# Squares of the RG-LRU decays: products on GpSimd in place of a second exponential on ScalarE

## What was changed

A set of gates has one exponential on ScalarE, which gives the decay itself. Its square is a product on GpSimd, placed in GpSimd's queue one unit behind the gates (`("sq", "g", 1)`). The wait for a free slot of the ring goes to GpSimd with it, and the roots wait for the new semaphore.

```diff
@@ pool_prog
             for part, j, a in merged(("rope", "p", 1), ("qk", "K", 2), ("vg", "G", 2), ("cache", "V", 2), ("xw", "x", 2), ("sw", "s", 2),
-                                     ("gw", "g", 3), ("H", "H", 0)):
+                                     ("gw", "g", 3), ("sq", "g", 1), ("H", "H", 0)):
...
+                elif part == "sq":
+                    for d in dirs_of(a):
+                        k = N_SET * j + SET_NR[(a, d)]
+                        A_, M_ = arr(Abk, Afw, Apr, a, d), root_slot(j, a, d)
+                        e.wait_ge(a_ok, k + 1)
+                        if k >= 8:
+
+                            pj, ps = divmod(k - 8, N_SET)
+                            e.wait_ge(w_ok, N_SET * pj + W_TO[SETS[ps][0]])
+                        e.tensor_tensor(M_, A_, A_, ALU.mult).then_inc(a2_ok, 1)
@@ act_prog
                         e.wait_ge(self_act, v)
-                        if k >= 8:
-
-                            pj, ps = divmod(k - 8, N_SET)
-                            e.wait_ge(w_ok, N_SET * pj + W_TO[SETS[ps][0]])
-                        v = T.mark(e.activation(out=M_, in_=A_, func=AF.Exp, scale=lcon[:, j, 8 + d:9 + d], bias=lcon[:, j, 8 + d:9 + d]))
-                        e.wait_ge(self_act, v)
                         e.activation(out=A_, in_=A_, func=AF.Exp, scale=lcon[:, j, 4 + d:5 + d],
                                      bias=lcon[:, j, 4 + d:5 + d]).then_inc(a_ok, 1)
                 elif part == "R":
-                    e.wait_ge(a_ok, N_SET * j + BATCH[a][-1] + 1)
+                    e.wait_ge(a2_ok, N_SET * j + BATCH[a][-1] + 1)
```

More of the change, by code:

```diff
@@ L531, in build_program @@
         a_ok = sem("a_ok")
+        a2_ok = sem("a2_ok")
         in_ok = sem("in_ok")
@@ L951, in act_prog @@
                         k = N_SET * j + SET_NR[(a, d)]
-                        A_, I_, M_ = arr(Abk, Afw, Apr, a, d), arr(Ibk, Ifw, Ipr, a, d), root_slot(j, a, d)
+                        A_, I_ = arr(Abk, Afw, Apr, a, d), arr(Ibk, Ifw, Ipr, a, d)
                         if a == 8 and j >= 1:
```

## The computation

```python
def lru_coeffs(x, w_r, b_r, w_i, b_i, lam):
    r = jax.nn.sigmoid(jnp.einsum('btnc,ncd->btnd', xr, w_r).reshape(B, T, D) + b_r)
    i = jax.nn.sigmoid(jnp.einsum('btnc,ncd->btnd', xr, w_i).reshape(B, T, D) + b_i)
    log_a = -LRU_C * r.astype(jnp.float32) * jax.nn.softplus(-lam.astype(jnp.float32))
    a = jnp.exp(log_a)
    mult = jnp.sqrt(-jnp.expm1(2.0 * log_a))
    return a, mult * (i * x).astype(jnp.float32)

def sublayer(...):
    ...                                    # norm, input projection, rotary, differential attention
    u = centred_conv(x_lru, conv_w, conv_b)
    a_f, b_f = lru_coeffs(u, w_r[0], ...)  # forward
    a_b, b_b = lru_coeffs(u, w_r[1], ...)  # backward
    hf = linear_scan(a_f, b_f, h0_f, False)
    hb = linear_scan(a_b, b_b, h0_b, True)
    lru = (hf + hb).astype(x.dtype) * jax.nn.silu(g_lru)
    out = jnp.concatenate([att, lru], axis=-1) @ w_out
```

## The kernel as it stood

| | |
|---|---|
| median of 3 runs | 2,475.11 us (2,472.21 to 2,561.36) |
| profiled execution, its own time | 2,470.3 us |
| its span, slowest core | 2,468.8 us (cores 2,449.6 to 2,468.8) |
| busy: TensorE, ScalarE, VectorE, GpSimd | 2,118.0, 1,782.6, 1,115.5, 356.3 us |
| chain that ended last | PE 48%, ACT 20%, DVE 15%, issue 11%, DMA 4% |

### Its profile

One profiled execution on the slowest core, in us unless ns is written; L12 is line 12 of the kernel. 1 busy time (PEld: TensorE's weight loads), 2 busy tenths in 40 slices (PEclk: granted clock), 3 DMA queues, 4 the chain that ended last, 5 costly groups with the idle time before them and its releaser, 6 DMA issues.

```text
span 2468.8 us, 53954 instructions; the slowest of 8 cores (2449.6 to 2468.8 us)
## 1 busy us (share of the span) xinstructions
PE 2118.0 (86%) x19237; PEld 1262.8 (51%) x19344; DVE 1115.5 (45%) x2408; ACT 1782.6 (72%) x2302; POOL 356.3 (14%) x270
## 2 busy tenths in 40 slices
PE   4758877968787888877999999999999999999697
PEld 0545452625344454535665556556565665666343
DVE  1464757566666677674224223242523333132321
ACT  1344756665757577665999989999999999999211
POOL 0211313122120313130200100000000000000143
PEclk8789998989899999988999999999999999999899
DMA  8654433434242526224602002020201002002285
GB/s 268 142 186 102 122 67 93 86 83 95 77 108 62 121 65 133 72 79 171 156 6 100 21 6 100 4 83 6 83 4 63 26 4 83 6 8 57 64 230 171
DMA packets 180025, 210.73 MB, mean 85 GB/s; under 512 B 77234, under 2 KB 138930, under 8 KB 176564
## 3 DMA queue, kind: packets, MB, share of 16 engines
q1 hardware_dynamic: 129508, 164.24, 21.3%
q0 software_dynamic: 50256, 43.03, 9.5%
HBM read 165.13 MB, written 62.05 MB: 92 GB/s over the span
## 4 chain that ended last, share of the span: by engine, by line
PE 48%; ACT 20%; DVE 15%; issue 11%; DMA 4%; DVEq 1%; POOL 1%; ACTq 0%; SPq 0%; POOLq 0%
PE psum L1466 17%; ACT arena L988 12%; PE psum L1447 10%; PE psum L1281 7%; PE psum L1513 6%; PE psum L1341 3%; DVE arena L1143 2%; ACT arena L971 2%; PE psum L1389 2%; ACT arena L979 1%; ACT arena L964 1%; DVE arena L1166 1%; DMA arena<-w_ada 1%; DMA g_d<-arena 1%; PE psum L1288 1%
## 5 line engine op out<-in xcount | busy, mean ns | idle before, releaser
L988 ACT ACTIVATE arena<-psum 128x1024 bf16<-128x1024 f32 (+1 forms) x1184 | 1088.8, 1065 | 51.5 <-PE psum L1447 49.7
L1466 PE MATMUL psum<-arena 128*128 128x129 bf16 x9344 | 726.9, 222 | 3.4 <-DVE arena L1191 3.4
L1466 PEld LDWEIGHTS psum<-arena 128*128 128x128 bf16 x9344 | 533.4, 98 | 255.1 <-issue 253.1
L1447 PE MATMUL psum<-arena 64*128 64x512 bf16 (+1 forms) x2368 | 462.6, 381 | 39.2 <-ACT arena L988 32.5
L1281 PE MATMUL psum<-arena 128*128 128x512 bf16 x1731 | 424.3, 393 | 41.5 <-ACT arena L931 12.1
L1281 PEld LDWEIGHTS psum<-arena 128*128 128x128 bf16 x1792 | 176.6, 101 | 261.4 <-issue 84.4
L1191 DVE COPY arena<-psum 128x387 f32<-128x387 f32 (+1 forms) x120 | 54.4, 509 | 527.7 <-PE psum L1466 527.7
L1341 PEld LDWEIGHTS psum<-arena 128*128 128x128 bf16 x3840 | 238.7, 102 | 35.4 <-issue 19.3
L1341 PE MATMUL psum<-arena 128*128 128x128 bf16 x3840 | 247.0, 227 | 10.9 <-ACT arena L919 4.2
L1447 PEld LDWEIGHTS psum<-arena 64*128 64x128 bf16 x2368 | 136.1, 93 | 191.7 <-issue 78.1
L815 POOL TENSOR_TENSOR arena<-arena 128x512 bf16<-128x512 f32 x96 | 135.5, 1413 | 422.9 <-DVE arena L1089 381.7
(11 more groups left out here) (131 smaller groups left out, 1946.7 us busy)
## 6 DMA issues: line engine op xcount, KB each, us to landing
arena<-xs SPq DMA_DIRECT2D x48, 512.0 KB, 6.1
arena<-rope_cos SPq DMA_DIRECT2D x64, 256.0 KB, 3.1
arena<-rope_ssin SPq DMA_DIRECT2D x64, 256.0 KB, 3.8
arena<-w_ada POOLq DMA_DIRECT2D x12, 1024.0 KB, 9.7
v_d<-arena SPq DMA_DIRECT2D x80, 130.0 KB, 2.6
kT_d<-arena SPq DMA_DIRECT2D x80, 128.0 KB, 3.0
g_d<-arena SPq DMA_DIRECT2D x40, 256.0 KB, 2.7
mix_d<-arena SPq DMA_DIRECT2D x80, 128.0 KB, 1.9
```

Source lines behind the costliest of these rows:

```text
L988: e.activation(out=Et[n % NE][:, :, 0:nq], in_=psum[:, 2 * ss_:2 * ss_ + 2, 0:nq], func=AF.Exp, scale=0.125).then_inc(e_ok, 1)
L1447: ins = e.matmul(bank(2 * ss_ + m)[:, 0:nq], lhsT=k_tile(n)[m * 64:(m + 1) * 64, :], rhs=q_cols(n)[m * 64:(m + 1) * 64, :], start=True, st ...
L1466: ins = e.matmul(region(r), lhsT=Et[n % NE][:, m, qs * 128:(qs + 1) * 128], rhs=v_tile(n), start=opens(n, r), stop=kt == nkt - 1, skip_gro ...
```

## Measured

New time over old: 0.9859, so faster.

The kernel with the products on GpSimd takes 2,438.6 us (median of 4 runs), against 2,473.7 us for the kernel before on the same chips: a ratio of 0.9859, 95% interval 0.9832 to 0.9886, or 35 us less. The profiled execution has a span of 2,435.6 us on its slowest core (cores 2,422.2 to 2,435.6).

The account below looks back on a forecast made before the run. In the first half no engine is full and matmuls stop for in-order hand-overs, many with ScalarE. 2,475 - 55 + 24 = 2,444 us, taken as 2,449 for a next wait or lower clock; 8 in 10 between 2,418 and 2,478.

Parts of the forecast that it names:

- The relief: ScalarE's queue in the first half: without 112 exponentials, at most about 55 us gained, some 60 passages at 0.90 us each.
- The way it works: First half, before attention: matmuls stop for in-order hand-overs, many of them with ScalarE, and there the change acts.
- The size of a product on GpSimd: 112 products of 128x512 f32 on GpSimd, sized by the rope add at 1,413 ns: about 158 us more.
- the price: GpSimd's in-order queue: rope adds behind products come later, VectorE's 23.7 us wait for them doubles, 24 us lost.
- this slowing: VectorE slowed by GpSimd's traffic, named as something that could place the time higher, with no size given.
- The slot wait: The 12.4 us wait for a free slot of the roots moves from ScalarE to GpSimd, stopping rope adds instead of exponentials.
- The clock: A next wait behind the freed queue, here DVE, or a lower granted clock: 2,449 us taken in place of 2,444.
- The way to the slower side: GpSimd, standing at products, holds up rope adds by 2.8 us in 30 or more places (84 us): about 2,500 us.

## Looking back

### Why the prediction was right in direction and size, and where a step missed

**The main cause.** The kernel is 35 us faster (ratio 0.9859, 0.9832 to 0.9886) because ScalarE's in-order queue lost 112 exponentials of 810 ns, with the waits for a free slot before them (16.3 us on core 0), and other units' results behind them were handed over earlier. With the product left out as well, the stretch from the first to the last set of gates (mean of cores 0 and 1) took 831.0 us, against 882.2 before: 51 us for the relief alone. With the products in, it took 849.9 us: GpSimd gave back 19 us. Putting the exponential back beside the products made it 896.2 us, 14 more than before.

**The relief, forecast at 55 us.** The forecast took the 2% share of the exponential's line in the chain of waits, 49 us, as 60 of 112 passages, at 0.90 us each. The experiment gave 51 us in the stretch, and in the whole time 55 us (2.2% of 2,475 us) with the product cut to 64 columns, which costs next to nothing. The removed busy time was 91 us; the share of the chain was the right reading, and the busy time would have been nearly twice too much. That the sizes agree so closely is in part luck: a share of 2% as the page rounds it stands for 37 to 62 us, and in the chain from 130 to 1,130 us the line had 3.9 to 4.6% on five cores, 39 to 46 us.

**The way it works.** The forecast said that matmuls stop for hand-overs with ScalarE. They did. On core 0 the waits of TensorE for the copy of the convolution fell from 49.7 to 19.6 us, and those of VectorE from 97.3 to 57.2 us. With the exponential put back beside the products they were 44.9 and 97.0 us.

**The size of a product on GpSimd.** Forecast at 1,413 ns from the rope add, 158 us in all; measured 1,192 ns and 132.8 us. The add writes bf16 and the product f32, and no row before had the product's form exactly.

**The step that failed: the price.** The prediction said that VectorE's wait for the rope add would double from 23.7 us and that 24 us would be lost that way. In the same window, 320 to 1,160 us, the wait was 23.7 to 25.1 us on the eight cores before and 27.3 to 28.6 after, and without any product it was 24.8 to 28.4: the products hardly lengthened it. With the products moved four units later in GpSimd's order, so that rope adds come first, it was 26.6 to 28.6 us, and the stretch 9 us longer. The price, 19 us, came close to the forecast of 24 by another way, which is luck. A product of 64 columns, with all its waits and hand-overs, cost nothing (831.4 us). An operation of one operand and about the product's busy time (137.1 us, against 132.7) cost 10 us. The product itself, with two operands, cost 8.5 us more, and with it VectorE's operations on two SBUF operands took 17 us longer. The prediction had named this slowing as a thing that could place the time higher, and gave it no number.

**The slot wait.** Forecast to stop rope adds in place of exponentials: between 130 and 1,160 us ScalarE waited 16.3 us for a free slot before (core 0), GpSimd 2.9 us after. By the time GpSimd reaches the product, the slot is mostly free.

**The clock.** The last 5 us added to the sum were for a next wait or a lower granted clock. The clock did not fall: 0.948 to 0.953 on the cores before, 0.954 to 0.956 after. With the price, 19 us in place of 24, this makes the 10 us by which the forecast of 2,449 us was too high.

**The way to the slower side** needed 2.8 us for rope adds at 30 places on the path. It did not come about: from 130 to 1,160 us the wait for them grew by 4.7 us on core 0 and 8.6 on core 1.

**Open.** What makes up the 10 us of the one-operand operation is not settled. It was not GpSimd's busy time as such, since 183.9 us of it gave a stretch of 840.0 us and 137.1 us gave 841.3. The roots' wait grew from 0.5 to 4.1 us with it, and the rope wait from 43.8 to 47.0 on core 0 but not on core 1. Why products four units later cost 9 us more is not settled either. TensorE's granted clock between 225 and 1,050 us was 0.93 and 0.94 on cores 0 and 1 before, 0.95 on both after, and 0.93 and 0.94 again with the products four units later; whether that is a cause of some of these differences or follows from them, no run shows. Nor does one separate the exponentials from the slot wait that left ScalarE with them.

### What to carry to other kernels

When work moves off an engine that has in-order hand-overs, size the gain by the share of its line in the chain of waits, and not by its busy time (here 55 us by the chain, from a share rounded to 2%, 91 busy, 51 to 55 measured). When it moves to GpSimd, look at how many operations of VectorE take both operands from SBUF: GpSimd's 133 us of products lengthened them by 17.7 us. A short stand-in at the same place, with all waits kept, separates the order from the work itself. One of equal length with one operand shows what comes with the second operand (here 8.5 of 18.5 us), and one that is longer still shows whether the rest goes by busy time (here it did not).

### What the runs showed of the hardware

VectorE's scan of 512 columns took 1,284 ns as a median before and 1,285 after. On core 1 of the kernel after it took 1.80 to 2.10 us in the 12 cases in which a GpSimd product was under way as it began, and 2.03 to 2.11 in the 10 in which a rope add was. The mean over 64 scans went from 1,417 to 1,517 ns with the products and back to 1,416 with products of 64 columns; VectorE's product with one operand in PSUM stayed at 687 ns. The Trainium skill, SBUF — State Buffer, section "Who interferes with whom", says that a VectorE instruction with two SBUF inputs contends with a GpSimd instruction that reads SBUF, and that the first to start holds the shared port to its end. Here the trace agrees in the main. Two scans that began 0.72 and 0.73 us before the end of a product took 1.80 us, 0.52 longer than alone, so that some 0.2 us of the overlap did not delay them; one that began 0.18 us ahead of a product kept its 1.28 us. With one operand on GpSimd the trace does not agree so simply. A multiplication of 352 columns by a constant, put in the product's place, reads SBUF too and was itself lengthened (median 1,087 ns, longest 1,995), yet VectorE's scan stayed at 1,420 ns and its root product at 811 (799 without), and the 9 scans that began under such an operation took 1.28 to 1.51 us. Here the measurement decides: with one operand GpSimd was lengthened, and VectorE hardly was.

A multiplication by a constant on GpSimd, with one tensor operand, took 1,488 ns for 512 columns of f32 as a median, the product of two operands, here twice the same tile, 1,041 ns. The Trainium skill, GPSIMD Engine Reference, section "4.1 Engine selection", has operations of one input at roughly line rate and those of two about twice as slow as on VectorE. In this case the one with two inputs is the faster on GpSimd, and 1.5 times as slow as VectorE's product with the root (median 684 ns).
